# The triangle product of the stick-breaking heads as two fp32r products of a high and a low part

## The diff under test

The product of the triangle with `sp` is made in two fp32r products instead of one fp32 product. ACT rounds `sp` to `sp_hi`, DVE subtracts to get `sp_lo`, both in a new step "halves" at +3 and +12 of the table, one step after "scores"; PE waits for `sp_lo` instead of `sp`. The triangle is copied once to an fp32r tile `tri_exact`, by ACT, in step 6 of layer 0. `sp_lo` takes the place of `t1`, and `sp_hi` that of `wT`. The `ones` product stays fp32 and reads `sp`.

```diff
-    PAIR_STEPS = {"scores": (2, 11), "second": (5, 14), "values": (6, 17), "turn": (9, 20)}
+    PAIR_STEPS = {"scores": (2, 11), "halves": (3, 12), "second": (5, 14), "values": (6, 17), "turn": (9, 20)}
...
+        with ExitStack() as halves:
+            halves.enter_context(nc.sbuf_tensor("zs_place", [P, 2 * PW], F32))
+            sp_lo = halves.enter_context(nc.sbuf_tensor("sp_lo", [P, 2, PW], F32R))
         scr = sb("scr", [P, 4 * COLS])
...
+        with ExitStack() as halves:
+            sp_hi = halves.enter_context(nc.sbuf_tensor("sp_hi", [P, 2, PW], F32R))
         wT = sb("wT", [P, 2, PW])
+        tri_exact = sb("tri_exact", [P, P], F32R)
...   ACT, layer 0, step 6
+                        act.wait_ge(consts, 2)
+                        nc.scalar.activation(tri_exact[:], tri_ge[:], ACT.Copy).then_inc(tri_ready, 1)
...   ACT
+                        elif name == "halves" and not fx:
+                            n = 4 * L + 2 * q + p
+                            act.wait_ge(sp_ready, n + 1)
+                            if np_:
+                                act.wait_ge(o_ps, np_)
+                            nc.scalar.activation(sp_hi[:], sp[:], ACT.Copy).then_inc(sp_hi_ready, 1)
...   DVE
+                        elif name == "halves" and not fx:
+                            dve.wait_ge(sp_hi_ready, 4 * L + 2 * q + p + 1)
+                            nc.vector.tensor_tensor(sp_lo[:], sp[:], sp_hi[:].bitcast(F32), ALU.subtract).then_inc(sp_lo_ready, 1)
...   PE
-                            pe.wait_ge(sp_ready, 4 * L + 2 * q + p + 1)
+                            pe.wait_ge(tri_ready, 1)
+                            pe.wait_ge(sp_lo_ready, 4 * L + 2 * q + p + 1)
                             for a in range(2):
-                                nc.tensor.matmul(X[:, 2 + a, 0:PW], tri_ge[:], sp[:, a], start=True, stop=False)
+                                nc.tensor.matmul(X[:, 2 + a, 0:PW], tri_exact[:], sp_hi[:, a], start=True, stop=False)
+                                nc.tensor.matmul(X[:, 2 + a, 0:PW], tri_exact[:], sp_lo[:, a], start=False, stop=False)
                                 ins = nc.tensor.matmul(X[:, 2 + a, P:2 * P], ones[:], sp[:, a, 2 * P:PW],
                                                        start=False, stop=True)
```

More of the change, by code:

```diff
@@ L170, in trunk @@
         a_lo = sb("a_lo", [P, CH, BLOCKS * P], F32R)
+        PW = 3 * P
+        with ExitStack() as halves:
+            halves.enter_context(nc.sbuf_tensor("zs_place", [P, 2 * PW], F32))
+            sp_lo = halves.enter_context(nc.sbuf_tensor("sp_lo", [P, 2, PW], F32R))
         scr = sb("scr", [P, 4 * COLS])
-        PW = 3 * P
         zs = scr[:, 0:2 * PW].rearrange("p (a n) -> p a n", a=2)
@@ L314, in trunk @@
         rev_ps = sem("rev_ps")
+        sp_hi_ready = sem("sp_hi_ready")
+        sp_lo_ready = sem("sp_lo_ready")
+        tri_ready = sem("tri_ready")
         arg_ready = sem("arg_ready")
```

## What the kernel has to compute

```python
z = jnp.einsum('bhqd,bhkd->bhqk', q_blk, kk) * scale
mask = jnp.arange(key_len)[None, :] < q_pos[:, None]
sp = jnp.where(mask, jax.nn.softplus(z), 0.0)
sp_b = sp.reshape(b, h, nq, nk, BLOCK_Q)
within = jnp.einsum('bhqnj,js->bhqns', sp_b, tri_incl)      # the triangle product
...
rev = (within + after[..., None]).reshape(b, h, nq, key_len)
w = jnp.exp(jnp.where(mask, z - rev, -jnp.inf))
return jnp.einsum('bhqk,bhkd->bhqd', w, vv)
```

## Where the time went without the edit

| | us |
|---|---|
| median of three runs | 2285.01 |
| lowest and highest | 2283.44, 2285.74 |
| the profiled execution | 2284.17 |
| its span in the trace | 2282.5 |
| PE busy in it | 2218.7 |
| DVE, ACT, POOL busy | 1565.8, 1238.1, 382.3 |

### Profiler output for the unedited kernel

One profiled execution on the slowest core, in us unless ns is written; L12 is line 12 of the kernel. 1 busy time (PEld: TensorE's weight loads), 2 busy tenths in 40 slices (PEclk: granted clock), 3 DMA queues, 4 the chain that ended last, 5 costly groups with the idle time before them and its releaser, 6 DMA issues.

```text
span 2282.5 us, 29187 instructions
## 1 busy us (share of the span) xinstructions
PE 2218.7 (97%) x10239; PEld 1826.4 (80%) x10239; DVE 1565.8 (69%) x1709; ACT 1238.1 (54%) x1525; POOL 382.3 (17%) x206
## 2 busy tenths in 40 slices
PE   8999999999999999999999999999999999999993
PEld 6888888888888888888877888888878888888883
DVE  4466686666655566565554457686669999999996
ACT  5445454454444344444435455454457888888883
POOL 1211221222222222222212121112200000000002
PEclk9999999999999999999999999999999999999997
DMA  7464545555555656555555454555599999999994
GB/s 244 148 194 152 184 162 185 184 177 192 184 184 184 202 184 202 184 184 184 185 183 166 152 183 148 177 198 168 195 339 371 385 389 390 389 391 390 389 389 157
DMA packets 266173, 527.62 MB, mean 231 GB/s; under 512 B 14916, under 2 KB 19128, under 8 KB 264952
## 3 DMA queue, kind: packets, MB, share of 16 engines
q1 hardware_dynamic: 259792, 500.68, 64.1%
q0 software_dynamic: 6112, 25.96, 3.0%
q10 hardware_dynamic: 200, 0.05, 0.0%
HBM read 514.05 MB, written 15.75 MB: 232 GB/s over the span
## 4 chain that ended last, share of the span: by engine, by line
PE 83%; DVE 8%; issue 3%; ACT 3%; DMA 1%; POOL 1%; ACTq 0%; DVEq 0%; POOLq 0%; SPq 0%
PE acc L1522 20%; PE acc L1523 20%; PE acc L1524 20%; PE acc L1805 5%; PE acc L1807 5%; PE acc L1806 5%; DVE w_lo L981 2%; ACT w_hi L654 2%; DMA scr<-tokens_dram,slot_token 1%; PE X L1796 1%; PE X L1630 1%; DVE sm L986 1%; PE X L1539 1%; POOL raw L623 1%; DVE nat L1122 1%
## 5 line engine op out<-in xcount | busy, mean ns | idle before, releaser
L654 ACT ACTIVATE w_hi<-raw 128x1024 fp32r<-128x1024 f32 x744 | 778.7, 1058 | 614.7 <-PE acc L1524 564.0
L981 DVE TENSOR_TENSOR w_lo<-raw,w_hi 128x1024 fp32r<-128x1024 f32 x606 | 757.8, 1270 | 481.0 <-ACT w_hi L654 478.8
L1522 PE MATMUL acc<-w_hi,a_hi 128*128 128x512 f32 x1632 | 643.9, 395 | 3.9 <-DVE w_lo L981 2.4
L1524 PE MATMUL acc<-w_hi,a_lo 128*128 128x512 f32 x1632 | 636.6, 390 | 0.0
L1523 PE MATMUL acc<-w_lo,a_hi 128*128 128x512 f32 x1632 | 636.2, 390 | 0.0
L563 POOL TENSOR_TENSOR w_lo<-raw,w_hi 128x1024 fp32r<-128x1024 f32 x138 | 338.3, 2451 | 1309.0 <-ACT w_hi L654 1009.3
L1522 PEld LDWEIGHTS acc<-w_hi,a_hi 128*128 128x128 f32 x1632 | 307.0, 188 | 67.6 <-DVE w_lo L981 3.8
L1524 PEld LDWEIGHTS acc<-w_hi,a_lo 128*128 128x128 f32 x1632 | 306.8, 188 | 65.0
L1523 PEld LDWEIGHTS acc<-w_lo,a_hi 128*128 128x128 f32 x1632 | 307.1, 188 | 61.4
L1805 PE MATMUL acc<-w_hi,a_hi 128*128 128x512 f32 x752 | 299.4, 398 | 3.4 <-DVE w_lo L981 3.4
L1807 PE MATMUL acc<-w_hi,a_lo 128*128 128x512 f32 x752 | 293.6, 390 | 0.0
(11 more groups left out here) (222 smaller groups left out, 1492.4 us busy)
## 6 DMA issues: line engine op xcount, KB each, us to landing
raw<-in_w_in SPq DMA_DIRECT2D x112, 1024.0 KB, 5.1
raw<-in_moe_w_gate SPq DMA_DIRECT2D x64, 1024.0 KB, 8.6
more_raw<-in_moe_w_up SPq DMA_DIRECT2D x64, 1024.0 KB, 9.2
raw<-in_dense_w_gate SPq DMA_DIRECT2D x44, 1024.0 KB, 5.1
raw<-in_dense_w_up SPq DMA_DIRECT2D x44, 1024.0 KB, 5.1
raw<-in_dense_w_down SPq DMA_DIRECT2D x44, 1024.0 KB, 5.1
raw<-in_w_out SPq DMA_DIRECT2D x32, 1024.0 KB, 5.3
raw<-in_moe_w_down SPq DMA_DIRECT2D x32, 1024.0 KB, 7.3
```

What stands on the lines that cost most here:

```text
L654: nc.scalar.activation(w_hi[:, slot], raw_tile(tile)[1][:, u % TILE_UNITS], ACT.Copy)\
L981: nc.vector.tensor_tensor(w_lo[:, slot], raw_tile(u // TILE_UNITS)[1][:, u % TILE_UNITS], w_hi[:, slot].bitcast(F32), ALU.subtract).then_i ...
L1522: nc.tensor.matmul(dst, hi, w_hi[:, slot, c], start=first and c == 0, stop=False)
L1524: ins = nc.tensor.matmul(dst, lo, w_hi[:, slot, c], start=False, stop=last and c == UNIT_CHUNKS - 1)
```

## Measured

New time over old: 1.0035, so close to no change.

The changed kernel takes 2292.22 us (median of seven runs, 2291.33 to 2293.45) against 2285.01 us before (seven runs): a ratio of 1.0035, with a 95% interval of 1.0026 to 1.0045, or 6 to 10 us slower. The profiled execution took 2291.73 us, its span is 2290.0 us. The forecast was 2293.6 us.

The account below looks back on a forecast made before the run. PE was taken as the bound in the attention stage; second pairs losing 4.6 us and first pairs 4.0 made 8.6 us slower, from 2284.17 to 2292.8, on the median 2293.6 us, with a range of 2288.2 to 2297.5.

Parts of the forecast that it names:

- What bounds the kernel: Attention stage: PE, busy 97% of the span, is the bound; its longest single wait there is 0.7 us.
- the splits that are queued behind the new steps: ACT's and DVE's splits behind the new waits in second pairs: covered by the PE work between.
- What PE saves: Triangle product: two fp32r products for one fp32 product save 0.59 us a pair, 4.7 us in eight pairs.
- The prices of the chain: Before PE's triangle product: copy to `sp_hi` 0.85 us, subtraction to `sp_lo` 0.96 us, plus steps between engines.
- Second pairs: Triangle of second pairs: PE starts 1.67 us later, gets 0.59 back, so each costs 1.08 us; four cost 4.6.
- The extra 0.28 us: One second pair in layer 1: slack 0.28 us smaller because its masks end later, so it costs 1.36 us.
- First pairs: Values step of first pairs: DVE's second split stands behind POOL, so it is 1.0 us late, 4.0 us in four.
- The sum: Whole kernel: 4.6 us from second pairs and 4.0 from first pairs, 8.6 us slower, median 2293.6 us; chance 0.64.
- The rivals: POOL not in between, 2289.1, 0.15; POOL before `sp_lo`, 2298.8, 0.08; faster, 2280.3, 0.05; clock falls, 2303.6, 0.04.
- POOL's order: First pairs: POOL's subtraction goes after `sp_lo` and ahead of DVE's second split, ending at 114.34.

Follow-up runs that it names:

- the halves of second pairs, unread: Kernel before the change, fp32 product and wait kept, plus ACT and DVE making the halves in second pairs only, read by nobody: 2286.34 us, ratio 1.0008.
- the run with the low part first: Changed kernel with DVE making the low part ahead of that step's weight split in first pairs: 2284.75 us, ratio 1.0003 to the kernel before.
- the run with the products alone: Changed kernel without the step "halves"; fp32r products read a constant tile and PE waits for `sp`: 2280.31 us, ratio 0.9985 to the kernel before.
- the run with the high part first: Changed kernel with ACT making the high part ahead of that step's weight split in second pairs: 2291.74 us, ratio 1.0032 to the kernel before.

## Afterwards

### Why the prediction was right

**What bounds the kernel.** PE in the attention stage, and every microsecond that it is made to wait is lost: this held up to the one place that follows DVE, the turn of the second quad's second pair, whose 0.7 us the prediction saw and did not use. In the changed kernel that wait fell to 0.6, so it absorbed only 0.1 us a layer. The forecast also took the splits that are queued behind the new steps to be covered by PE's work. In the changed kernel no wait came of them, but PE had just been held up itself there; the halves of second pairs, unread, cost 1.0 us a layer.

**What PE saves.** Forecast 0.59 us a pair, measured 0.59 to the next unit with no wait ahead of it. After a wait the first product takes 0.25 us to the next instead of 0.17 (111.79 to 112.04, against 110.43 to 110.60), so in the changed kernel 0.52 is left (143.47 to 144.60 is 1.13, against 1.65).

**The prices of the chain.** The copy was taken as 0.85 us and the subtraction as 0.96; the changed kernel's eight of each:

```profile
L835 ACT ACTIVATE sp_hi<-sp x8: 845/847/850, 108.7 to 1416.6; 128x768 fp32r<-128x768 f32 x8
```

```profile
L1205 DVE TENSOR_TENSOR sp_lo<-sp,sp_hi x8: 952/956/959, 110.7 to 1417.5; 128x768 fp32r<-128x768 f32 x8
```

**Second pairs.** Forecast 1.08 us late each. The values step of the first quad's second pair, before and after:

```profile
151.18 0.38 PE L1675 MATMUL X<-nat,wT 128*128 128x128 f32 x2
```

```profile
152.88 0.38 PE L1697 MATMUL X<-nat,wT 128*128 128x128 f32 x2
```

From one values step to the next go 36.12 us (116.76 to 152.88) instead of 34.90 (116.28 to 151.18): 1.22, of which 0.13 is the restart of PE behind the values wait of the first pair (116.76 to the turn at 126.41 is 9.65, against 9.52). In the second quad of layer 0 it is 1.39; there PE also reaches the triangle 0.15 us later, since two products of the scores start 0.3 us apart instead of 0.2, for a reason that the trace does not show. Without the values wait, in the run with the low part first, it is 1.06 to 1.09. That this comes within 0.02 of the forecast is in part luck: the chain from the masks to PE takes 2.02 us and not 2.09, and the products give back 0.52 and not 0.59. The extra 0.28 us for the one pair in layer 1 did not come: its wait is 1.45 us like the others. The later masks of the earlier trace rows, where POOL had started 0.37 us ahead of the first mask, are there in the run with the products alone too, and in none of the other seven traces.

**First pairs.** Forecast 1.0 us late, and the order of events (PE 0.46 late at the triangle, POOL ahead of the second split, L1189 behind it) as it was found; measured 0.94, and 1.07 with the restart. Most of the difference is the step from ACT to PE, taken as 0.14 us, where the exponential ends at 116.71 and PE starts at 116.76. That a POOL instruction which has asked goes ahead of DVE's next one, read in the second pairs of the kernel before, decided this, and moving one instruction showed it.

**The sum.** Forecast 8.6 us. The last turn of the stick-breaking pairs in layer 0, before and after:

```profile
238.61 0.66 PE L1683 MATMUL X<-ident,ob 128*128 128x128 f32 x4 [0.69 <-DVE ob L1214]
```

```profile
242.46 0.66 PE L1705 MATMUL X<-ident,ob 128*128 128x128 f32 x4 [0.58 <-DVE ob L1234]
```

In the trace layer 0's attention stage loses 4.3 us (the turn at 242.46 against 238.61, and 0.46 for the earlier start), layer 1's 4.4 (1438.29 against 1431.08 is 7.2, and 2.8 of it stood there when the stage began): 8.7. The parts are not as close as the sum: from values step to values step, first pairs lost 3.7 us in all (forecast 4.0), second pairs 5.2 (4.6), and 0.2 came back at the turns. The span grew by 7.5: the earlier start took 0.46 off, and the clock, which the sum left as it was, some 1 us at the end of layer 0 (below). The median grew by 7.2; that its other executions lost and saved in the same places is not shown, as only one has a trace.

**The rivals.** POOL's order was as forecast in all four first pairs, and the attention stages of the changed kernel, up to the last turn, had a granted clock of 1.00 throughout. `tri_exact` cost nothing: PE was 0.49 us ahead of the kernel before when ACT made it, at 37.4 us, and 0.46 us ahead at the first pair.

### What to carry to other kernels

A cheaper product that needs a freshly made operand is worth what is left after its chain: lay the copy, the subtraction and the semaphore steps (from one engine's end to the next one's start) against the slack between the old operand and PE's arrival, here 2.0 us against 0.4 in second pairs, and 3.1 against 2.6 in first pairs, where DVE makes a split in between. On DVE, ask what each inserted instruction pushes to behind POOL's next one, since one place in the order was worth 1.7 us, three times the saving of the product itself. And find the steps where PE already waits a little: work added anywhere ahead of them on the engine that they follow is paid there, even when nobody reads its result.

### What the runs showed of the hardware that was not expected

The granted clock fell differently in executions that had the same waits. At the end of layer 0 both kernels wait 1.5 and 2.4 us, and the stretches (busy us of PE, PEld, DVE, ACT, POOL; granted clock; DMA) of before and, in the second fence, of after are:

```profile
1179.00:1190.00 11.00, 8.63 (x30) 6.79 (x28) 2.40 (x2) 3.02 (x3) 2.36 (x1) 0.69 0.30 95
1663.00:1667.00 4.00, 4.00 (x24) 2.94 (x24) 3.29 (x8) 2.69 (x8) 0.00 (x0) 0.63 1.00 341
```

```profile
1183.00:1194.00 11.00, 8.63 (x34) 6.86 (x33) 2.93 (x3) 3.51 (x4) 2.37 (x1) 0.84 0.30 95
1670.00:1674.00 4.00, 4.00 (x37) 3.25 (x37) 3.81 (x10) 2.80 (x9) 0.00 (x0) 1.00 1.03 383
```

A mean of 0.69 over 11 us is 6.8 us at 1.2 GHz (0.31 x 11 / 0.5), and 0.84 is 3.5 us. PE's start in layer 1 was 2.8 us behind the kernel before, after 3.9 us at the last turn of layer 0, so the shorter stretch gave some 1 us back. In front of the router, where both wait 2.0 us, before fell to 1.2 GHz and after did not; there PE then waited 1.4 us for gathered rows instead, and nothing was gained.

And the length of a wait alone did not decide it. In the changed kernel four waits of 1.45 us between products left the clock at 2.4 GHz, as in the stretch

```profile
142.00:148.00 6.00, 4.55 (x24) 4.00 (x24) 4.53 (x5) 3.66 (x5) 0.00 (x0) 1.00 0.72 215
```

while with the products alone the clock fell shortly after a turn for which PE had waited 1.1 us, its four transposes, and a wait of 0.5 us for a low part:

```profile
236.70:240.00 3.30, 3.30 (x9) 2.53 (x9) 3.30 (x4) 1.60 (x3) 2.34 (x1) 0.50 0.69 204
```

The same happened behind such a turn in the run with the halves of second pairs unread (0.50 from 240.9 to 244.0). Nor did this sequence decide it. In the run with the high part first PE waits 1.1 us, makes the four transposes and waits 0.5 us in both layers; behind this the clock stayed in layer 0 and fell in layer 1:

```profile
243.30:246.60 3.30, 3.30 (x15) 2.70 (x15) 3.30 (x4) 2.03 (x4) 2.33 (x1) 1.00 0.71 217
1438.50:1442.00 3.50, 3.33 (x9) 2.64 (x10) 3.50 (x5) 1.96 (x4) 2.17 (x1) 0.64 0.63 188
```

A stretch of 3.3 us at 0.50 is 1.6 us lost, in some executions and not in others. The eleven executions with the halves of second pairs unread go from 2281.57 us, at a mean granted clock of 0.993, to 2288.42 us, at 0.990. So a difference of a microsecond or two between two single executions of this kernel need not come from the edit. What decides whether the clock falls was not tried and stays open.
